# Depthwise convolution on TensorE: sixteen 32x32 products in place of four 64x64, with a new order of the q/k items

**Profile.** The page is one execution under the profiler, slowest core; times in us unless marked ns, Lnnn a source line. Parts: engine busy times, 40 slices in busy tenths (PEclk is TensorE's granted clock), DMA queues, the critical chain, the costliest instruction groups (busy, mean ns, idle before and its releaser), DMA issues.

```text
span 1736.1 us, 34127 instructions; the slowest of 8 cores (1719.9 to 1736.1 us)
## 1 busy us (share of the span) xinstructions
PE 1646.7 (95%) x10354; PEld 863.6 (50%) x10354; DVE 801.5 (46%) x2078; ACT 748.7 (43%) x1649; POOL 372.1 (21%) x589
## 2 busy tenths in 40 slices
PE   4889999999999999999898799999999999999998
PEld 3545555655555444444353355555555554444443
DVE  4336748475464322222434376574845642112137
ACT  4665555645443233333245456555554431112123
POOL 3202213031130122322211031230302211222322
PEclk9989999999999999999899999999999999999999
DMA  7942322224021534342954223132230241212157
GB/s 191 189 75 46 74 38 45 36 57 80 14 38 34 101 79 105 83 105 68 267 155 125 50 44 56 33 60 38 51 70 3 41 84 22 49 25 49 25 151 261
DMA packets 121006, 135.25 MB, mean 78 GB/s; under 512 B 91136, under 2 KB 99456, under 8 KB 116608
## 3 DMA queue, kind: packets, MB, share of 16 engines
q1 hardware_dynamic: 111328, 79.86, 17.4%
q0 software_dynamic: 9504, 53.22, 17.0%
HBM read 142.22 MB, written 23.07 MB: 95 GB/s over the span
## 4 chain that ended last, share of the span: by engine, by line
PE 90%; DMA 3%; issue 2%; ACT 2%; SPq 1%; DVE 1%; POOL 0%; DVEq 0%; ACTq 0%; POOLq 0%
PE ps_u L474 31%; PE ps_b L474 26%; PE ps_n L474 13%; PE ps_p L474 8%; PE ps_s L474 7%; PE ps_u L540 4%; DMA y<-yo 1%; DMA xin<-x 1%; SPq L380 1%; DMA cst<-consts 1%; ACT qkt L824 1%; PE ps_n L739 1%; PE ps_n L491 0%; SPq L393 0%; ACT L824 0%
## 5 line engine op out<-in xcount | busy, mean ns | idle before, releaser
L474 PE MATMUL ps_u<-xT,wqk 128*128 128x512 bf16 x976 | 234.8, 386 | 9.9 <-ACT qkt L824 5.7
L474 PE MATMUL ps_b<-wog,xT 128*128 128x512 bf16 x1024 | 241.7, 379 | 0.4
L1172 DVE SCALAR_TENSOR_TENSOR cst<-cst,gx,ps_p 128x512 f32<-128x512 f32 x168 | 125.1, 745 | 177.6 <-PE ps_p L474 177.0
L1418 POOL TENSOR_SCALAR cbf<-cst,gx 128x512 bf16<-128x512 f32 x120 | 98.2, 818 | 280.0 <-DVE cst L1172 274.5
L1466 POOL TENSOR_TENSOR mgT<-tA,tB 128x512 bf16<-128x512 f32 x64 | 80.9, 1264 | 348.0 <-DVE tB L1299 348.0
L474 PEld LDWEIGHTS ps_u<-xT,wqk 128*128 128x128 bf16 x976 | 95.7, 99 | 115.0 <-issue 21.1
L474 PEld LDWEIGHTS ps_b<-wog,xT 128*128 128x128 bf16 x1024 | 99.4, 98 | 95.4 <-issue 1.4
L860 ACT CAST qkpre<-ps_u 128x512 bf16<-128x512 f32 x122 | 71.4, 587 | 137.0 <-PE ps_u L474 128.9
L824 ACT ACTIVATE tmp<-ps_n,rr 128x256 f32<-128x256 f32 x128 | 60.7, 474 | 147.0 <-DVE rr L1254 147.0
L474 PE MATMUL ps_b<-wv,xT 128*128 128x256 bf16 x768 | 99.5, 272 | 0.0
L824 ACT ACTIVATE tgs<-ps_b 128x256 f32<-128x256 f32 x256 | 84.2, 381 | 26.9 <-PE ps_b L474 23.9
(11 more groups left out here) (264 smaller groups left out, 2867.5 us busy)
## 6 DMA issues: line engine op xcount, KB each, us to landing
xin<-x SPq DMA_DIRECT2D x32, 512.0 KB, 5.1
w<-w POOLq DMA_DIRECT2D x16, 1024.0 KB, 9.4
ybT<-x SPq DMA_DIRECT2D x32, 512.0 KB, 6.3
wog<-w_og POOLq DMA_DIRECT2D x8, 1024.0 KB, 9.4
y<-yo SPq DMA_DIRECT2D x16, 512.0 KB, 4.5
y<-ybT SPq DMA_DIRECT2D x15, 512.0 KB, 3.6
wv<-w_v POOLq DMA_DIRECT2D x8, 544.0 KB, 6.4
wqk<-w_k POOLq DMA_DIRECT2D x8, 512.0 KB, 6.5
```

The lines of the kernel that those rows point to most:

```text
L474: ins = e.matmul(out, l, r, start=(i == 0), stop=(i == n - 1))
L1172: e.scalar_tensor_tensor(cst32[:, n % 2, :, :], cst32[:, (n - 1) % 2, :, :], gxs(GK, 0 if fwd else 1, H % NH, i), src, ALU.mult, ALU.add). ...
L1418: e.tensor_scalar(cbf[:, (t + 1) % 2, :, 0:256], cst32[:, m % 2, :, :], gxs(GS, 0, h, t + 1), 1.0, ALU.mult, ALU.mult).then_inc(g_cf, 1)
```

**Timings so far.**

| what | value |
|---|---|
| time, median of 3 runs (lowest to highest) | 1739.39 us (1737.41 to 1739.89) |
| the profiled execution's own time | 1738.19 us |
| span of the profiled core, the slowest | 1736.1 us |
| spans of the 8 cores | 1719.9 to 1736.1 us |
| granted TensorE clock, mean by core | 0.985 to 0.990 |
| TensorE busy | 1646.7 us (95%) |
| VectorE, ScalarE, GpSimd busy | 801.5, 748.7, 372.1 us |
| chain that ended last: share of TensorE | 90% |

**Reference program.**

```python
D_MODEL, BATCH, SEQ, MLSTM_HEADS, HEAD_DIM, CONV_WIDTH, CHUNK = 1024, 16, 2048, 4, 256, 5, 128

proj = jnp.einsum('bsd,de->bse', rms_norm(x, norm_pre_g), w_in)
u_a, z_a, q, k, v, o, z_b, gates, g_a, g_b = jnp.split(proj, split_points, axis=-1)
...
qk = jax.nn.silu(centred_depthwise_conv(jnp.concatenate([q, k], axis=-1), conv_qk_w, conv_qk_b))
q, k = jnp.split(qk, 2, axis=-1)
...
h_fwd = mlstm_direction(qh, kh, vh, i_pre[0], f_pre[0])
h_bwd = flip(mlstm_direction(flip(qh), flip(kh), flip(vh), flip(i_pre[1]), flip(f_pre[1])))
...
merged = jax.nn.sigmoid(g_a + b_merge[0]) * p_a + jax.nn.sigmoid(g_b + b_merge[1]) * p_b
return x + rms_norm(merged @ w_out, norm_post_g)
```

**Change tried.** The convolution becomes one item ("C", 0, g) for all four blocks of a stretch: 5 taps x 4 blocks x 4 row strips = 80 products of 32x32, a row strip r of block `turn` going to output strip (r + turn) % 4 in a bank of its own. The parameters of taps and bias are rolled to match. q and k before the convolution get buffers for all four blocks (`qpre`, `kpre`), so NU = 32 units become NI = 20 items a head. Stretches are taken from the last to the first (except for the very first head), half of the projection items of the third and fourth heads move one head ahead, and eight of the pooling products (`u_step`) move into the head before. A table chooses the banks by stage. The prologue has eight x buffers in place of four, and loads the identity alone ahead of the other constants.

```diff
-            def unit(H, k):
-                kind, ci, g = unit_of(H, k)
...
-                    for j in range(5):
-                        col = slice(g * 512 + j, g * 512 + j + 512)
-                        for oh in range(2):
-                            for ih in range(2):
-                                rows, s = slice(ih * 64, ih * 64 + 64), (oh + ih) % 2
-                                ins = e.matmul(unit_bank(H, k + ih)[oh * 64:oh * 64 + 64, :], diag[rows, ci + s, j, :], qkpre[rows, s, col],
-                                               start=(j == 0), stop=(j == 4))
-                                if j == 4 and oh == 1:
-                                    ins.then_inc(p_un, 1)
+            def item(H, k):
+                kind, ci, g = item_of(H, k)
...
+                if item_free[n] > 0:
+                    e.wait_ge(a_un, item_free[n])
+                banks = item_banks[n]
...
+                    e.wait_ge(a_un, max(n_item(H, ("Q", c, gg)) for c in range(4) for gg in needs(g)) + 1)
                     for j in range(5):
                         col = slice(g * 512 + j, g * 512 + j + 512)
+                        for ci, bk, turn in LANES:
+                            for r in range(4):
+                                rows, o = slice(r * 32, r * 32 + 32), (r + turn) % 4 * 32
+                                ins = e.matmul(banks[bk][o:o + 32, :], diag[rows, ci, j, :], qk_pre[ci][rows, col],
                                                start=(j == 0), stop=(j == 4))
+                ins.then_inc(p_un, 1)
```

The order of items, their steps and their banks:

```diff
+    def q4(g):
+        return [("Q", ci, g) for ci in (2, 3, 0, 1)]
+    def conv(g):
+        return [("C", 0, g)]
+    order_x = q4(0) + q4(1) + conv(0) + q4(2) + conv(1) + q4(3) + conv(2) + conv(3)
+    order_o = [("Q", ci, g) for a in (0, 2) for c0 in (2, 0) for g in (a, a + 1) for ci in (c0, c0 + 1)] + [u for g in range(NG - 1, -1, -1) for u in conv(g)]
+    order_b = q4(3) + q4(2) + conv(3) + q4(1) + conv(2) + q4(0) + conv(1) + conv(0)
+    order_f = q4(3) + q4(2) + q4(1)[:2] + conv(3) + q4(1)[2:] + conv(2) + q4(0) + conv(1) + conv(0)
+    BACK_ALL = (0, 1, 2, 3, 4, 5, 6, 6, 7, 8, 8, 9, 9, 10, 11, 11, 12, 12, 13, 14)
+    BACK = (0, 1, 2, 3, 4, 6, 7, 8, 9, 10, 12, 14)
+    AHEAD = 2 * NG
+    U_AHEAD, U_BACK = 8, 14
+    U_FWD = (4, 5, 6, 7, 9, 10, 11, 12, 14, 15)
+    UNDER = {4: 1, 5: 1, 6: 1, 7: 1, 8: 1, 9: 1, 10: 1, 11: 1, 12: 2, 13: 1, 14: 1, 15: 2}
...
+    def ahead_items(P, t):
+        return [t // 2] if P % NH < NH - 2 and t % 2 == 1 else []
...
+    U_AT = {3: 1, 4: 1, 5: 1, 6: 2, 7: 1, 8: 1, 9: 1, 10: 2, 11: 2, 12: 2, 13: 2, 14: 1, 15: 2, 16: 1}
...
+        RINGS = {"begin": (ps_u0, ps_u1, ps_na, ps_nb), "out": (ps_u0, ps_u1), "late": (ps_u0, ps_u1, ps_s, ps_p),
+                 "end": (ps_nb, ps_nc, ps_b, ps_na), "back": (ps_u0, ps_u1, ps_nb, ps_nc), "ahead": (ps_u0, ps_u1)}
...
+        LANES = ((2, 0, 0), (3, 1, 1), (0, 2, 2), (1, 3, 3))
```

On ScalarE one item is four Silu evacuations with one release behind the last:

```diff
-                    act(qkt[H % 2][:, ci, g * 512:(g + 1) * 512], src, AF.Silu, bias=par[:, P_CB + cg:P_CB + cg + 1]).then_inc(a_un, 1)
+                    for ci, bk, _ in LANES:
+                        cg = (0 if ci < 2 else 8) + (H % NH) * 2 + ci % 2
+                        ins = act(qkt[H % 2][:, ci, g * 512:(g + 1) * 512], item_banks[n][bk], AF.Silu, bias=par[:, P_CB + cg:P_CB + cg + 1])
+                    ins.then_inc(a_un, 1)
```

The prologue's loads:

```diff
             def load_x(sq, t):
-                n = sq * NT + t
-                if n >= 4:
-                    e.wait_ge(v_xn, n - 3)
-                e.dma_start(out=xin[:, t % 4, :], in_=x_d[sq, t * 128:(t + 1) * 128, :]).then_inc(x_ld[t % 4], 16)
+                if t >= 8:
+                    e.wait_ge(v_xn, t - 7)
+                e.dma_start(out=xin_at(t), in_=x_d[sq, t * 128:(t + 1) * 128, :]).then_inc(x_ld[t % 8], 16)
...
-                    e.dma_start(out=cst[:, 0:512], in_=cst_d[:, 0:512]).then_inc(c_in[0], 16)
+                    e.dma_start(out=cst[:, 0:128], in_=cst_d[:, 0:128]).then_inc(c_in[0], 16)
+                if t == 3:
+                    e.dma_start(out=cst[:, 128:512], in_=cst_d[:, 128:512]).then_inc(c_in[5], 16)
```

More of the change, by code:

```diff
@@ L66, in _params @@
     cw = np.asarray(inp["conv_qk_w"][0], np.float32)
[L67 to L70, removed]
+    cw = cw.reshape(5, 16, 128)
+    cw = np.concatenate([np.roll(cw[:, 0:8], 64, 2), cw[:, 8:16]], 1)
+    p[:, P_CW:P_CW + 80] = cw.transpose(2, 1, 0).reshape(128, 80)
+    cb = np.asarray(inp["conv_qk_b"][0], np.float32).reshape(8, 2, 128)
+    cb = np.stack([cb[:, 0], np.roll(cb[:, 1], 32, 1)], 1)
+    p[:, P_CB:P_CB + 16] = cb.reshape(16, 128).T
     bm = np.asarray(inp["b_merge"][0], np.float32)
@@ L108, in build @@
     y_d = dt("y", [NSEQ, S, D], F32, "ExternalOutput")
[L111 to L136, removed]
@@ L137, in build @@
-    K0 = sum(UNDER.values())
[L139 to L152, removed]
+    def q4(g):
+        return [("Q", ci, g) for ci in (2, 3, 0, 1)]
@@ new lines, in n_item, with last_q, back_items @@
+    def n_item(H, u):
+        return H * NI + order_of(H).index(u)
+    def last_q(H, half):
+        return max(n_item(H, u) for u in order_of(H) if u[0] == "Q" and u[1] // 2 == half) + 1
+    def back_items(P, i):
+        if P % NH == 0:
+            return [k for k in range(NI) if BACK_ALL[k] == i]
+        if P % NH < NH - 1:
+            return [AHEAD + j for j in range(NI - AHEAD) if BACK[j] == i]
+        return []
+    def ahead_items(P, t):
+        return [t // 2] if P % NH < NH - 2 and t % 2 == 1 else []
@@ new lines, in u_step @@
+    def u_step(P, s):
+        if P % NH == NH - 2:
+            return [(s - NT) // 2] if s >= NT and s % 2 == 1 else []
+        if P % NH == NH - 1:
+            if s < NT:
+                return [U_AHEAD + s] if s < U_BACK else []
+            return [U_AHEAD + U_BACK + U_FWD.index(s - NT)] if s - NT in U_FWD else []
+        return []
+    V_AT = {0: 3, 1: 3, 2: 4, 3: 4, 4: 5, 5: 5, 6: 5, 7: 6, 8: 6, 9: 7, 10: 7, 11: 7, 12: 8, 13: 8, 14: 9, 15: 9}
+    U_AT = {3: 1, 4: 1, 5: 1, 6: 2, 7: 1, 8: 1, 9: 1, 10: 2, 11: 2, 12: 2, 13: 2, 14: 1, 15: 2, 16: 1}
@@ L154, in build @@
+    G_AT = 9
+    K_AT = {3: 0, 6: 1, 10: 2, 13: 3}
     with contextlib.ExitStack() as es:
@@ L208, in build @@
             yb = tile(st, "yb", [4, 256], BF16)
-            diag = tile(st, "diag", [4, 5, 64], BF16)
+            diag = tile(st, "diag", [4, 5, 32], BF16)
         with contextlib.ExitStack() as st:
             pad(st, "padb0", 49312)
-            xin = tile(st, "xin", [4, 1024])
+            xin0 = tile(st, "xin0", [4, 1024])
+        with contextlib.ExitStack() as st:
+            pad(st, "padb3", 16928)
+            xin4 = tile(st, "xin4", [4, 1024])
+        with contextlib.ExitStack() as st:
+            pad(st, "padb4", 82080)
             xjunk = tile(st, "xjunk", [1024], BF16)
@@ L267, in fold_at, with xin_at @@
             return ybT[:, (5, 6, 7, 0)[p]].rearrange("p (c j) -> p c j", c=8)
+        def xin_at(t):
+            return (xin0 if t % 8 < 4 else xin4)[:, t % 4, :]
         def xre_at(k):
@@ L305, in build, with stage_of @@
         ps_unit = (ps_u0, ps_u1)
-        ps_unit0 = (ps_u0, ps_u1, ps_b, ps_nc)
+        RINGS = {"begin": (ps_u0, ps_u1, ps_na, ps_nb), "out": (ps_u0, ps_u1), "late": (ps_u0, ps_u1, ps_s, ps_p),
+                 "end": (ps_nb, ps_nc, ps_b, ps_na), "back": (ps_u0, ps_u1, ps_nb, ps_nc), "ahead": (ps_u0, ps_u1)}
+        out_slots = [t for t in sorted(U_AT) for _ in range(U_AT[t])]
+        def stage_of(H, k):
+            if H == 0:
+                return "begin"
+            if H % NH == 0:
+                return "end" if out_slots[k] == NT else "out" if item_of(H, k)[0] == "Q" else "late"
+            return "ahead" if H % NH > 1 and k < AHEAD else "back"
+        item_banks, item_free, used, at_ = [], [], {}, (None, 0)
+        for H in range(NSEQ * NH):
+            for k in range(NI):
+                st_ = (H, stage_of(H, k))
+                if at_[0] != st_:
+                    at_ = (st_, 0)
+                ring = RINGS[st_[1]]
+                mine = [(at_[1] + j) % len(ring) for j in range(1 if item_of(H, k)[0] == "Q" else 4)]
+                at_ = (st_, at_[1] + len(mine))
+                mine = [ring[j] for j in mine]
+                names = [id(b) for b in mine]
+                item_banks.append(mine)
+                item_free.append(max(used.get(m, 0) for m in names))
+                for m in names:
+                    used[m] = H * NI + k + 1
+        first_late = order_o.index(("C", 0, NG - 1))
         ps_bw = (ps_p, ps_s)
@@ L318, in sem @@
             return es.enter_context(nc.semaphore(name))
-        c_in = [sem("c_in%d" % i) for i in range(5)]
-        x_ld = [sem("x_ld%d" % i) for i in range(4)]
+        c_in = [sem("c_in%d" % i) for i in range(6)]
+        x_ld = [sem("x_ld%d" % i) for i in range(8)]
```

(158 more changed lines are left out.)

89 lines of the change are left out of this document (44 added, 45 removed).

**After the run.** New time over old: 1.0236, so slower.

The changed kernel took 1781.72 us (median; before, beside it, 1739.64 us). The ratio is 1.0236, with a 95% interval of 1.0213 to 1.0258: slower by 2.4%, where 1694 us was forecast. Medians are over all runs and ratios over fast runs alone, since in some runs, whatever the kernel, the cores of a die show a lower clock and take longer (here one of four, 2070.04 us at 0.808).

The account below looks back on a forecast made before the run. TensorE, busy for 95% of the span, was taken to set the end. Convolution 33, second sequence 7, first tail 4 and prologue 4, less 3, gave 45 us saved, so 1694 us, range 1665 to 1725.

Parts of the forecast that it names:

- The convolution's own gain: Convolution on TensorE: 64 groups of 1.21 us become 32 of about 1.4 us, saving 33 us.
- the worst case of the forecast: Convolution: 80 products bound by issue or PSUM writes, over 2.4 us a group; about 1750 us; slower by over 0.2%: 0.08.
- One release for four Silu evacuations, and moved items: I take off 3 us: Banks held near 2.7 us, and second-pass steps with less matmul work to hide VectorE: 3 us off the gain.
- The start of the second sequence: TensorE waits and low-clock convolution groups there, together 12 us; four banks for the last items should save about 7 us.
- The prologue and the first head: First product's 17.3 us wait: small identity load saves 2 to 3 us, eight x buffers 2 more.
- The 4 us that four banks were to save: Tail after the first x tiles: waits and slow groups of about 8 us, of which 4 us counted as saved.

Follow-up runs that it names:

- run 80: Not a follow-up run: "run" is a verb here, for sixteen 32x32 tiles executing 80 products of 512 columns in 1.28 us in the changed kernel.

**Why the prediction was wrong.**

**The main cause.** The kernel became slower because each convolution item now ends in a bunch of four PSUM evacuations behind which TensorE waits. In the changed kernel an item ends with four Silu evacuations back to back, 2.4 us, and one release behind the last. The next projection waits for a bank, and the next state product waits for v, which ScalarE evacuates behind the burst. TensorE's waits for these evacuations rose from 23.2 to 71.9 us, 49 us more. Cutting each item into two of two blocks, with the new order of the projections kept, brought them to 14.1 us and the time to 1744.65 us, 35 us less by ratios, although TensorE then has about 36 us more convolution to do than in the changed kernel. Keeping the four-block item, but releasing banks two by two and putting the v evacuation between the pairs of Silus, brought 1753.31 us against 1781.72 (23 us less by ratios) and the waits to 47.6 us, without a change to any product. And with the same convolution time on TensorE, 2.4 us a stretch, four-block items (of 64x64 products) took 1793.57 us and two-block items (of 32x32 products) 1744.65. What is shown is that the bunching of ScalarE's evacuations costs most of the time. The new order and the new loads, with two-block items, net to the 0.35% by which that kernel is over the kernel before; it does the same convolution work on TensorE. They are not free of loss in the first head: there that kernel waits 4.5 to 26.9 us for the transposed k, by core, where the kernel before waits at most 1.0 us.

The Trainium skill, page "TensorEngine Tiling (Array Packing)", section "PSUM Bottleneck", says that tiling speeds up TensorE and leaves PSUM evacuation as it was, so that the copy out of PSUM can become the limit. The trace agrees: 1.28 us of products, then 2.4 us of Silus.

**The convolution's own gain: right.** The forecast took 1.4 us an item and 33 us in all. The trace has 1.28 us, so 64 x 1.21 - 32 x 1.28 = 36 us less TensorE work, and this did come off TensorE: with the items made of 64x64 products again, 36 us of work longer, TensorE's waits for evacuations did not shrink (74.3 us), and the time rose by 19 us by ratios although the mean clock was higher. Neither issue nor PSUM writes slowed sixteen tiles; the worst case of the forecast, more than 2.4 us an item, did not come. The Trainium skill, page "TensorE: Matmul & The Clock Gate", section "Measured speedup vs the span model", has a measured speedup of 10.6 times for sixteen tiles of 32x32; no run here timed the tiles one by one.

**"One release for four Silu evacuations, and moved items: I take off 3 us": this step failed.** The forecast saw the late release, but gave it and the moved items together 3 us, and added up the gains because TensorE was busy for 95% of the span. TensorE's waits for ScalarE's evacuations grew by 49 us. The other half of the term came about as large as the whole was put: the waits for VectorE's masked scores (sp) in the forward passes rose from 9.9 to 13.1 us. A backward step shows what was missed. With the old group, 1.21 us of convolution and about 1.2 us of other products on TensorE stood against two Silus, a cast of the state and a v evacuation, 2.1 us in a row: near balance. The item holds TensorE as long as the group did, 1.28 us, but brings ScalarE four Silus, so that the row takes 3.3 us. The pass went from 41.5 us with TensorE busy throughout to 42.2 us with 6.2 us idle, although four projections had been moved out of it. ScalarE's share of the span, 43%, did not warn of this, since its work is the same in sum and only bunched.

**The clock: not in the forecast.** The mean clock of the slowest core fell from 0.985 to 0.973; by (1 - clock) x span this is 48 us of full clock missing instead of 26, so about 22 us. The backward passes read above ran at 1.00; 15 of the 22 us lie between 60 and 200 us, in the first head, where the mean clock was 0.85 instead of 0.96 and TensorE idled for 37 us instead of 11. With 64x64 products in the same items TensorE idled there for 35 us, and the clock was 0.93; over the whole run it was 0.985 to 0.988 on the eight cores, against 0.973 to 0.982. So waits of this size alone do not bring the clock down so far. The kernel with 64x64 products differs in two things, longer groups and no stop inside an item, and no run separates them.

**The start of the second sequence: wrong.** 7 us were to be saved by four banks. With all four taken by one item there is no bank for the next: waits of 2.80 and 3.13 us for Silu evacuations, and a stop of 4.08 us inside an item, took the place of 4.52, 1.61 and 3.81, and the projection at 983.88 us still ran at the low clock.

**The prologue and the first head: right on the loads, wrong on the sum.** The first wait fell from 17.3 to 11.0 us, where 2 to 3 us were forecast for it and 2 more for the x buffers. Yet the first state products began at 117.7 us instead of 106.0. The 4 us that four banks were to save where this head's convolution ends were not saved: the waits for Silu evacuations there are 3.66 and 2.68 us, where they were 3.35 and 1.51. And k now comes out of the convolution together with q, so that the transposed k is waited for 8.7 us (0 to 15.3 us by core), and TensorE stops for 5.1 us inside an item. With the order of the last two items exchanged the wait for k fell to 0.9 us and the stop inside an item grew to 16.5 us, on the slowest core of each: the time stayed, 1782.47 us. Which traffic would have to move is open; that was not tried.

Of the 43 us, then, by the slowest core: 36 us less convolution, 49 us more waits for evacuations, some 22 us of clock, about 14 us for k and for the stop in the first head, less 6 us at the start. That sums to 43 us. It can be checked in two halves: TensorE's busy time should change by 22 - 36 = -14 us and changed by -15; its idle time should change by 49 + 14 - 6 = 57 us and changed by 58. The other waits, some longer and some shorter, about cancel, so single terms are less certain than the sum looks.

**What to carry to other kernels.**

When products are regrouped, look at the step in which they stand and write down what the evacuating engine does in it, in order: where that row becomes longer than TensorE's products of the step, TensorE waits for the difference, however cheap the products are, and the saving elsewhere has to pay for it. Keep evacuations in small groups with a release each, and put the one that the next product needs ahead of those that nothing waits for. A busy share near 95% says that an engine sets the time now, not that it will after its work is cut.

**What the hardware showed beyond that.**

- Sixteen 32x32 tiles in four banks run 80 products of 512 columns in 1.28 us; 20 products of 64x64 took 1.21 us.
- TensorE can stop inside a run of products that has no wait, while the DMA queues are full: 5.1 us at about 95 us and 4.1 us at about 976 us in the changed kernel, 16.5 us in the variant with two items exchanged. The two-block items stopped too (2.2 to 10.7 us, on all eight cores), and so did the items with two releases (3.0 to 9.0 us, longest stop by core). With half as many convolution products (64x64) no stop inside an item was seen on any core, nor in the kernel before, and the instruction queue moved 90 packets instead of 100. The Trainium skill, page "Runtime: NRT & Kernel Launch", section "Instruction fetch mechanics", says that instructions are refilled in blocks of 16 KiB, at a cost mostly hidden. The block size agrees with the page of the profile (100 packets, 1.64 MB); these stops, if they are refills, are not hidden, and the measurement decides.
- With nearly the same total of waits (122 to 145 us by core with 32x32 products, 118 to 137 us with 64x64), the mean clock was 0.973 to 0.982 and 0.985 to 0.988. The stops inside items came only with the first, so the size of the products is not shown to be the cause.
